# SSD scan: VectorE instead of GpSimd weights x with dt and D

## Chip, cores and metric

One core of a Trainium2 chip runs the whole program. The metric is the device time of one execution in microseconds; the lower the better.

## The reference, cut to what matters

Two layers of a hybrid transformer block on 256 context and 256 latent tokens, width 1024: a modulated norm, one wide projection, three branches (gated linear attention, windowed attention, SSD), a gated merge of the branches, and a mixture of 16 experts. All in float32. The SSD branch has 16 heads of 64 channels, and scans both ways in chunks of 128 tokens:

```
y_intra = einsum('btsh,bsh,bshp->bthp', cb * decay, dtc, xc)      # decay = exp(cum[t] - cum[s]), causal
y_inter = einsum('bthn,bhpn->bthp', cc_h, h) * exp(cum)
...
y = y_f + flip(y_b) + ssd_d * xs
```

`xc` is x after convolution and SiLU, `dtc` the step size dt of each token and head, `ssd_d` the number D of each head. The change concerns who multiplies x with dt (once for each direction) and x with D.

## The kernel before

The kernel is written engine by engine: each engine has its own list of instructions in program order, and semaphores order them between engines. The first layer works on four tiles of 128 tokens, the second layer's scan on the two latent tiles.

The scan of a layer (`pe_scan`, the inner functions of `dve_ssd`, a loop of `pool_layer`) goes tile by tile; a tile has 8 steps k (two directions, four groups of four heads). Over the whole scan the steps are numbered kq = 8q + k. One step is a pipeline:

- TensorE `spread` (L909): four matmuls that broadcast the summed decays of four heads into one of three PSUM banks.
- VectorE `diff` (L1700, the difference, then L1703, the clamp at zero).
- ScalarE (L1459): exp.
- VectorE `decay` (L1710): the product with the masked C B product `cbm`, into one of two buffers `mm`.
- TensorE `within` (L923): four products of `mm` with the weighted x in `xw[q % 2][d]`, summed in PSUM.

On TensorE the order of step kq is spread(kq), then a group of another projection where one is due, then within(kq - 2). The projection groups (`fills`, matmuls of L862) stand in the first layer behind spread(3) and spread(7) of each tile, in the second layer, which has six groups on 16 steps, behind the steps 2, 5, 7, 10, 13 and 15. A projection group's input in `ring` is loaded by SP's queue.

On VectorE the order of step k of a tile is diff(k), then decay(k - 1); at k = 0 of every tile but the first `evacuate` (L1717) of the tile before stands in its place, which adds the PSUM sums to `ys`; decay(7) ends the tile. Before the 8 steps of a tile stand the two mask products (L1729, L1730) that make `cbm` from TensorE's L933. Ahead of the loop VectorE makes the weights `wd` (L1688, L1690).

GpSimd makes `xw` (x times dt, L694, once for each direction) and `ys` (x times D, L697) for each tile. It starts when `wd` is ready and works through the tiles in order; as there are two pairs of `xw`, it waits from the third tile on until the products of the tile two before are done. After all tiles it weights x for the state updates (L706) and scales the branches. TensorE's first product of a tile waits for the tile's three operations (semaphore `pool_x`), and so does `evacuate`.

Of the kernel before, what the change touches and what calls it, by code (L numbers as in the profile page):

```python
# [8 lines left out]
ALU = mybir.AluOpType  # L9
# [3 lines left out]
P = 128  # L13
# [4 lines left out]
TT = TOK // P  # L18
# [17 lines left out]
SH, SP = 16, 64  # L36
# [144 lines left out]
def plan():  # L181
# [3 lines left out]
    for l in range(NL):  # L185
        for kind, index, owner in plan_layer(l)[1]:
            block = BLOCK[kind](index) if kind in BLOCK else (kind, 0)
            if (owner, block) not in load_of:
# [30 lines left out]
               "small_in": 16 * 3, "cols_in": 16, "bias_in": 64, "mod_saved": 64, "tok_zero": 16, "x_saved": 16, "row_saved": 16, "tok_got": 16,  # L219
               "x_again": 16 * (TT + 2), "tok_put": 16 * 2 * TT, "y_first": 16 * TT, "y_rest": 16 * TT, "rest_in": 48,  # L220
               "modT2_full": 1, "modc2_ready": 1, "merge_acc": 2 * KO, "x_tile": TT, "x_final": TT, "conv_acc": 12, "conv_done": 12, "ct_full": 10, "ct_done": 10,
               "pool_x": 3 * TT, "wx_ready": 6, "upd_full": 6, "s_ready": 6, "inter_full": 6, "inter_done": 6, "yt_full": 4 * TT}
FIRST_LAYER.update({sem: len(names.split()) for sem, names in STEPS.items()})
FIRST_LAYER.update({n: 2 * first for n, first in NORMS.items()})
for _names, _n in (
# [7 lines left out]
def build(nc, I, out):  # L233
    loads, groups, find = plan()
    with ExitStack() as ctx:
# [60 lines left out]
        def view(ap, *shape):  # L296
            names = "abcd"[:len(shape)]
            spec = "p (" + " ".join(names) + ") -> p " + " ".join(names)
            return ap.rearrange(spec, **dict(zip(names, shape)))
# [130 lines left out]
        def s(name, l):  # L430
            name, _ = SHARED.get(name, (name, 0))
            key = f"{name}_{l}" if own(name) else name
            if key not in made:
                made[key] = sem(key)
            return made[key]
# [221 lines left out]
        def pool_layer(pool, link, l):  # L657
# [28 lines left out]
                mod_save(pool, l)  # L686
            pool.wait_ge(s("ct_done", l), count("ct_done", l, 10))
            pool.wait_ge(s("w_ready", l), count("w_ready", l, 1))
            for q, t in enumerate(tiles):
                x3 = view(xs[:, t, :], SH, SP)  # L690
                for d in range(2):
                    if q >= 2:
                        pool.wait_ge(s("ymm_done", l), count("ymm_done", l, 8 * (q - 1)))
                    pool.tensor_tensor(view(xw[q % 2][d], SH, SP), x3,  # L694
                                       dt[:, t, d * 16:d * 16 + 16].unsqueeze(2).to_broadcast([P, SH, SP]),
                                       ALU.mult).then_inc(s("pool_x", l), 1)
                pool.tensor_tensor(view(ys[:, t, :], SH, SP), x3,  # L697
                                   Rw("ssd_d").unsqueeze(2).to_broadcast([P, SH, SP]),
                                   ALU.mult).then_inc(s("pool_x", l), 1)
            pool.wait_ge(s("ymm_done", l), count("ymm_done", l, 8 * len(tiles)))  # L700
            for k in range(3):
                for d in range(2):
# [194 lines left out]
        def pe_scan(pe, l):  # L897
            tiles = tiles_of(l)
            pe.wait_ge(s("ct_done", l), count("ct_done", l, 10))

            def spread(q, t, k):
                kq = q * 8 + k
                if kq >= 3:

                    pe.wait_ge(s("diff_done", l), count("diff_done", l, kq - 2))
                d, quad = k // 4, k % 4
                for i in range(4):
                    h = d * 16 + quad * 4 + i
                    ins = pe.matmul(ps[:, SPREAD[kq % 3], i * P:(i + 1) * P],  # L909
                                    da[:, t, h:h + 1].to_broadcast([P, P]), tri[d], start=True, stop=True)  # L910
                ins.then_inc(s("bc_full", l), 1)

            def within(q, t, k):
                kq = q * 8 + k
                d, quad = k // 4, k % 4
                pe.wait_ge(s("m_ready", l), count("m_ready", l, kq + 1))
                if k == 0:
                    pe.wait_ge(s("pool_x", l), count("pool_x", l, 3 * q + 3))
                    if q:
                        pe.wait_ge(s("y_evac", l), count("y_evac", l, q))  # L920
                for i in range(4):
                    h = quad * 4 + i
                    ins = pe.matmul(ps[:, 5 + h // 8, (h % 8) * SP:(h % 8 + 1) * SP],  # L923
                                    mm[kq % 2][:, i * P:(i + 1) * P], xw[q % 2][d][:, h * SP:(h + 1) * SP],
                                    start=(d == 0 and h % 8 == 0), stop=(d == 1), skip_group_check=True)
                ins.then_inc(s("ymm_done", l), 1)
            pe.wait_ge(s("cum_ready", l), count("cum_ready", l, 1))
            steps = []
            for q, t in enumerate(tiles):
                if q:  # L930
                    pe.wait_ge(s("cbm_ready", l), count("cbm_ready", l, q))
                for g in range(2):
                    ins = pe.matmul(ps[:, 2, g * P:(g + 1) * P], bcT[:, g, t * P:(t + 1) * P],  # L933
                                    bcT[:, 2 + g, t * P:(t + 1) * P], start=True, stop=True)
                ins.then_inc(s("cb_full", l), 1)
                for k in range(8):
                    spread(q, t, k)
                    for kind, index in fills(l, q * 8 + k):
                        pe_group(pe, l, kind, index)
                    steps.append((q, t, k))  # L940
                    if len(steps) > 2:
                        within(*steps[-3])
            within(*steps[-2])
            within(*steps[-1])

            pe.wait_ge(s("y_evac", l), count("y_evac", l, len(tiles)))
            pe.wait_ge(s("cbm_ready", l), count("cbm_ready", l, len(tiles)))
            n_inter = 0
            for k in range(4):
                for d in range(2):  # L950
                    b = ORDER[d][k]
                    u = 2 * k + d
                    if k and b in tiles:
                        pe.wait_ge(s("s_ready", l), count("s_ready", l, u - 1))
                        if n_inter:
                            pe.wait_ge(s("inter_done", l), count("inter_done", l, n_inter))
                        for g in range(2):
                            ins = pe.matmul(ps[:, 2 + g, :], bcT[:, 2 + g, b * P:(b + 1) * P],
                                            state[:, d, g * 512:(g + 1) * 512], start=True, stop=True)
                        ins.then_inc(s("inter_full", l), 1)  # L960
                        n_inter += 1
                    if k < 3:
                        if u:
                            pe.wait_ge(s("s_ready", l), count("s_ready", l, u))
                        pe.wait_ge(s("wx_ready", l), count("wx_ready", l, u + 1))
                        for g in range(2):
                            ins = pe.matmul(ps[:, 5 + g, :], b_tm[:, b, g * P:(g + 1) * P],
                                            xw[0][d][:, g * 512:(g + 1) * 512], start=True, stop=True)
                        ins.then_inc(s("upd_full", l), 1)
                        if u < TT:  # L970
                            pe_group(pe, l, "attkv", u)
# [695 lines left out]
        def dve_ssd(dve, link, l):  # L1667
# [43 lines left out]
                                  bc_mid(cbm[:, k // 4, (k % 4) // 2, :], 4), ALU.mult).then_inc(s("m_ready", l), 1)  # L1711
            def evacuate(q, t):
                dve.wait_ge(s("ymm_done", l), count("ymm_done", l, 8 * (q + 1)))
                dve.wait_ge(s("pool_x", l), count("pool_x", l, 3 * (q + 1)))
                for g in range(2):
                    part = ys[:, t, g * 512:(g + 1) * 512]
                    ins = dve.tensor_tensor(part, ps[:, 5 + g, :], part, ALU.add)  # L1717
                ins.then_inc(s("y_evac", l), 1)

            dve.wait_ge(s("mod_saved", l), count("mod_saved", l, 64))  # L1720
            if l == 0:
                dve.wait_ge(s("y_zero", 0), count("y_zero", 0, 16 * XTRA))
            for q, t in enumerate(tiles):
                dve.wait_ge(s("cb_full", l), count("cb_full", l, q + 1))
                cb = view(ps[:, 2, 0:256], 2, P)
                if q:

                    dve.wait_ge(s("m_ready", l), count("m_ready", l, 8 * q))
                dve.tensor_tensor(cbm[:, 0], cb, bc_mid(upper, 2), ALU.mult)  # L1729
                dve.tensor_tensor(cbm[:, 1], cb, bc_mid(lower, 2), ALU.mult).then_inc(s("cbm_ready", l), 1)  # L1730
                dve.wait_ge(s("cbm_ready", l), count("cbm_ready", l, q + 1))
                for k in range(8):
                    diff(q, t, k)
                    if k:
                        decay(q, t, k - 1)
                    elif q:
                        evacuate(q - 1, tiles[q - 1])
                decay(q, t, 7)
            evacuate(len(tiles) - 1, tiles[-1])
            dve.wait_ge(s("y_evac", l), count("y_evac", l, len(tiles)))  # L1740
# [512 lines left out]
```

## Time and profile before

| what | value |
|---|---|
| runs before | 2918.79 us median of 3 (2916.49 to 2918.86) |
| profiled execution, its own time | 2917.48 us |
| its span, first to last instruction | 2915.7 us |
| mean granted TensorE clock | 0.942 of full |
| TensorE matmuls busy | 2631.5 us (90%) |
| VectorE busy | 693.4 us (24%) |
| ScalarE busy | 454.9 us (16%) |
| GpSimd busy | 199.8 us (7%) |
| scan of the first layer | about 229 to 376 us |
| scan of the second layer | about 1866 to 1941 us |

Busy shares are averages over stages with different limits. A stage's limit is read from its own waits and its own timeline. The granted clock of TensorE has two levels, 1.2 and 2.4 GHz, and is given as a share of full speed, 0.50 and 1.00.

### The profile page before, as it was taken

Reading aid. Unit: us, or ns where it says so; the run is one execution under the profiler, and the core shown is the slowest. Engines: PE = TensorE matmul, PEld = TensorE weight load, DVE = VectorE, ACT = ScalarE, POOL = GpSimd, SP = SyncE. Lnnn points to the kernel's source line nnn. Section 1 sums busy time; section 2 is a strip of 40 time slices with the busy share of each in tenths; the row PEclk is TensorE's granted clock in tenths of the full one; section 3 lists DMA queues with packets and bytes.
Section 4 is the critical chain, followed back from the end, with each engine's and each line's share of the span. In section 5 each row is a group of like instructions: output and inputs, shape, how many; then the busy total and the mean of one; then the engine's idle time right before and its main releaser. Section 6 shows DMA issues by size and latency. Waiting matters only on the chain.

```text
span 2915.7 us, 59274 instructions
## 1 busy us (share of the span) xinstructions
PE 2631.5 (90%) x27098; PEld 1601.1 (55%) x27098; DVE 693.4 (24%) x1420; ACT 454.9 (16%) x782; POOL 199.8 (7%) x189
## 2 busy tenths in 40 slices
PE   4898889999989969999999929998999689999995
PEld 2455654555544545666666514764778346666663
DVE  2424564211231320000000044346412300000001
ACT  2111113152200200000000022214240100000000
POOL 2002010003000020000000010110020000000000
PEclk7989999999999879999999959999999789999998
DMA  8431011011173279999999750211314299999994
GB/s 311 172 121 44 30 58 58 25 64 42 59 264 140 88 259 409 406 410 400 406 400 395 288 227 31 74 62 54 116 58 173 87 362 411 411 412 398 396 404 163
DMA packets 143217, 633.54 MB, mean 217 GB/s; under 512 B 13696, under 2 KB 28832, under 8 KB 108288
## 3 DMA queue, kind: packets, MB, share of 16 engines
q1 hardware_dynamic: 114832, 575.17, 50.8%
q0 software_dynamic: 13040, 43.36, 4.2%
q10 hardware_dynamic: 15232, 13.38, 1.3%
q8 instruction: 86, 1.41, 0.2%
q14 instruction: 27, 0.22, 0.0%
HBM read 605.00 MB, written 26.86 MB: 217 GB/s over the span
## 4 chain that ended last, share of the span: by engine, by line
PE 80%; DMA 6%; DVE 6%; issue 5%; ACT 2%; POOL 1%; ACTq 0%; POOLq 0%; DVEq 0%; SPq 0%
PE ps L862 33%; PE ps L1206 22%; PE ps L1231 11%; DMA arena<-in_w 2%; PE ps L1086 1%; PE ps L923 1%; PE ps L909 1%; PE ps L1190 1%; DMA ring<-in_w_mod 1%; PE ps L1110 1%; PE ps L1053 1%; PE ps L1219 1%; DVE hT L1635 1%; DMA ring<-in_w_in 1%; DMA arena<-y_scratch,slot_idx 1%
## 5 line engine op out<-in xcount | busy, mean ns | idle before, releaser
L1206 PE MATMUL ps<-arena,hT 128*32 128x256 f32 x13056 | 718.9, 382 | 6.2 <-DMA arena<-in_w 4.0
L1206 PEld LDWEIGHTS ps<-arena,hT 128*32 128x32 f32 x13056 | 420.3, 111 | 293.2 <-issue 7.8
L862 PE MATMUL ps<-hT,ring 128*128 128x512 f32 (+1 forms) x1280 | 482.8, 530 | 17.0 <-DMA ring<-in_w_in 10.9
L862 PEld LDWEIGHTS ps<-hT,ring 128*128 128x128 f32 x1280 | 244.5, 194 | 214.9 <-issue 183.3
L862 PE MATMUL ps<-ring,hT 128*128 128x512 f32 (+2 forms) x768 | 284.0, 528 | 3.0 <-DVE arena L1985 1.7
L2109 DVE TENSOR_TENSOR hT<-ps,arena 128x768 f32<-128x768 f32 x34 | 32.6, 958 | 1049.4 <-ACT arena L1585 1049.4
L862 PEld LDWEIGHTS ps<-ring,hT 128*128 128x128 f32 x768 | 145.4, 210 | 125.8 <-issue 122.2
L1231 PE MATMUL ps<-arena,hT 128*32 128x256 f32 x3264 | 187.2, 386 | 8.0 <-ACT hT L1589 8.0
L1231 PE MATMUL ps<-xb,hT 128*32 128x256 f32 x3264 | 182.3, 379 | 0.0
L862 PE MATMUL ps<-arena,ring 128*128 128x512 f32 (+1 forms) x512 | 171.3, 496 | 9.7 <-DMA ring<-in_w_br_b 3.7
L1231 PEld LDWEIGHTS ps<-arena,hT 128*32 128x32 f32 x3264 | 104.2, 111 | 78.0 <-issue 12.4
L1231 PEld LDWEIGHTS ps<-xb,hT 128*32 128x32 f32 x3264 | 106.0, 110 | 70.1
L862 PEld LDWEIGHTS ps<-arena,ring 128*128 128x128 f32 x512 | 98.5, 193 | 79.8 <-issue 61.8
L1585 ACT ACTIVATE arena<-ps 128x768 f32<-128x768 f32 x34 | 27.6, 811 | 590.3 <-PE ps L1206 590.2
L771 POOL DMA_INDIRECT hT<-h_scratch,tok_idx x36 | 32.7, 909 | 1045.9 <-PE ps L1190 985.2
L822 PE MATMUL ps<-ring,cond 128*2 128x128 f32 x1536 | 56.9, 316 | 42.9 <-DMA ring<-in_w_mod 38.7
L1914 DVE TENSOR_REDUCE small<-ps 128x1 f32<-128x512 f32 (+1 forms) x48 | 28.9, 603 | 269.4 <-PE ps L1089 178.4
L862 PE MATMUL ps<-ring,arena 128*128 128x512 f32 x192 | 83.3, 593 | 3.1 <-issue 1.8
L1575 ACT ACTIVATE arena<-ps 128x768 f32<-128x768 f32 x34 | 27.6, 812 | 369.9 <-PE ps L1231 369.9
L1381 ACT ACTIVATE arena<-ps 128x512 f32<-128x512 f32 (+1 forms) x54 | 29.7, 550 | 351.0 <-PE ps L862 351.0
L873 PE MATMUL ps<-consts,arena 128*128 128x128 f32 x112 | 22.2, 367 | 63.4 <-DVE arena L1628 49.5
L1190 PE MATMUL ps<-consts,hT 96*128 96x96 f32 x288 | 41.5, 289 | 37.6 <-DMA hT<-h_scratch,tok_idx 37.6
(290 smaller groups left out, 2197.5 us busy)
## 6 DMA issues: line engine op xcount, KB each, us to landing
arena<-in_w SPq DMA_DIRECT2D x170, 2048.0 KB, 10.3
xb<-in_w SPq DMA_DIRECT2D x34, 2048.0 KB, 10.6
ring<-in_w_in SPq DMA_DIRECT2D x30, 2048.0 KB, 8.0
ring<-in_w_mod SPq DMA_DIRECT2D x24, 2048.0 KB, 12.6
y_scratch<-arena ACTq DMA_DIRECT2D x136, 96.0 KB, 7.7
ring<-in_w_br_c SPq DMA_DIRECT2D x4, 2048.0 KB, 9.6
ring<-in_w_out SPq DMA_DIRECT2D x4, 2048.0 KB, 9.1
ring<-in_w_br_a SPq DMA_DIRECT2D x4, 1024.0 KB, 5.2
```

Source lines behind the costliest of these rows:

```text
L771: pool.indirect_dma_start(xg[0:CAP, :], None, h_dram, bass.IndirectOffsetOnAxis(ap=idx, axis=0))\
L822: ins = pe.matmul(ps[q, g["bank"], 0:P], cond[:, k, :], w[:, k, j * P:(j + 1) * P], start=(k == 0), stop=(k == KO - 1))
L862: ins = pe.matmul(dst, left(k), right(k), start=(k == 0), stop=(k == ks - 1))
L909: ins = pe.matmul(ps[:, SPREAD[kq % 3], i * P:(i + 1) * P], da[:, t, h:h + 1].to_broadcast([P, P]), tri[d], start=True, stop=True)
L923: ins = pe.matmul(ps[:, 5 + h // 8, (h % 8) * SP:(h % 8 + 1) * SP], mm[kq % 2][:, i * P:(i + 1) * P], xw[q % 2][d][:, h * SP:(h + 1) * SP] ...
L1053: ins = pe.matmul(dst, a, b, start=(n == 0), stop=(n == len(terms) - 1))
L1086: ins = pe.matmul(ps[:, 4 + n % 2, 0:w], a, kT2[lo:lo + 64, h // 4, 0:w], start=True, stop=(t < 2), skip_group_check=True)
L1190: ins = pe.transpose(ps[:, k // 4, (k % 4) * CAP:(k % 4 + 1) * CAP], xg[0:CAP, k::KO], ident[0:CAP, 0:CAP])
L1206: ins = pe.matmul(ps[32 * q:32 * q + 32, 2 + g, m * 256:(m + 1) * 256], xT[:, k, g * 32:(g + 1) * 32], ex_slot[slot][:, kk, q * 256:(q + 1 ...
L1231: ins = pe.matmul(ps[32 * q:32 * q + 32, 5 + g // 2, (g % 2) * 256:(g % 2 + 1) * 256], hidT[:, g * 2 + odd, q_in * 32:(q_in + 1) * 32], ex ...
L1381: act.activation(dst, ps[:, bank, 0:w], ACT.Copy, scale=scale).then_inc(free["act"], 1)
L2109: dve.tensor_tensor(hid, ps[:, 2:2 + NG32, 256:512], silu_h, ALU.mult).then_inc(s("hid_ready", l), 1)
```

## The change

The loop of GpSimd with L694 and L697 is taken out. VectorE gets a function `weigh(q, t)` with the same three operations on the same operands. It is called once for the first tile ahead of the loop (behind waits for the convolution's last rows), and then inside step k = 4 of each tile, behind diff(4) and decay(3), for the next tile. From the third tile on it waits for the products of the tile two before. The semaphore is renamed from `pool_x` to `x_weighed`, with the same counts.

```diff
@@ pool_layer
             pool.wait_ge(s("w_ready", l), count("w_ready", l, 1))
-            for q, t in enumerate(tiles):
-                x3 = view(xs[:, t, :], SH, SP)
-                for d in range(2):
-                    if q >= 2:
-                        pool.wait_ge(s("ymm_done", l), count("ymm_done", l, 8 * (q - 1)))
-                    pool.tensor_tensor(view(xw[q % 2][d], SH, SP), x3,
-                                       dt[:, t, d * 16:d * 16 + 16].unsqueeze(2).to_broadcast([P, SH, SP]),
-                                       ALU.mult).then_inc(s("pool_x", l), 1)
-                pool.tensor_tensor(view(ys[:, t, :], SH, SP), x3,
-                                   Rw("ssd_d").unsqueeze(2).to_broadcast([P, SH, SP]),
-                                   ALU.mult).then_inc(s("pool_x", l), 1)
             pool.wait_ge(s("ymm_done", l), count("ymm_done", l, 8 * len(tiles)))
@@ pe_scan, within
-                    pe.wait_ge(s("pool_x", l), count("pool_x", l, 3 * q + 3))
+                    pe.wait_ge(s("x_weighed", l), count("x_weighed", l, 3 * q + 3))
@@ dve_ssd
+            def weigh(q, t):
+                x3 = view(xs[:, t, :], SH, SP)
+                if q >= 2:
+                    dve.wait_ge(s("ymm_done", l), count("ymm_done", l, 8 * (q - 1)))
+                for d in range(2):
+                    dve.tensor_tensor(view(xw[q % 2][d], SH, SP), x3, bc(dt[:, t, d * 16:d * 16 + 16], SP), ALU.mult)\
+                        .then_inc(s("x_weighed", l), 1)
+                dve.tensor_tensor(view(ys[:, t, :], SH, SP), x3, bc(Rw("ssd_d"), SP), ALU.mult).then_inc(s("x_weighed", l), 1)
+
             dve.wait_ge(s("mod_saved", l), count("mod_saved", l, 64))
+            dve.wait_ge(s("ct_done", l), count("ct_done", l, 10))
             if l == 0:
                 dve.wait_ge(s("y_zero", 0), count("y_zero", 0, 16 * XTRA))
+            weigh(0, tiles[0])
             for q, t in enumerate(tiles):
...
                     elif q:
                         evacuate(q - 1, tiles[q - 1])
+                    if k == 4 and q + 1 < len(tiles):
+                        weigh(q + 1, tiles[q + 1])
                 decay(q, t, 7)
```

## Rows read from the trace of the kernel before

**Rows 1.** The page: span, and the chain that ended last, by engine.
```profile
span 2915.7 us, 59274 instructions
...
PE 80%; DMA 6%; DVE 6%; issue 5%; ACT 2%; POOL 1%; ACTq 0%; POOLq 0%; DVEq 0%; SPq 0%
```

**Rows 2.** Waits, 222 to 400 us: us in total, times, longest.
```profile
PEld ps L923 <- DVE arena L1710: 20.4, 8, 5.7
...
PE ps L923 <- DVE arena L1710: 18.3, 4, 5.5
```

**Rows 3.** Line L694, all instructions: ns min/median/max.
```profile
L694 POOL TENSOR_TENSOR arena<-xb,small x12: 1893/1900/2082, 228.8 to 1873.6; 128x1024 f32<-128x1024 f32 x12
```

**Rows 4.** GpSimd's timeline, second tile: start us, us, instruction, idle before.
```profile
270.37 3.76 POOL L694 TENSOR_TENSOR arena<-xb,small 128x1024 f32<-128x1024 f32 x2 [29.60 <-PE ps L923]
274.09 2.08 POOL L697 TENSOR_TENSOR arena<-xb,rows 128x1024 f32<-128x1024 f32 x1
```

**Rows 5.** VectorE's timeline, starts of the second and the fourth tile.
```profile
272.25 2.16 DVE L1703 TENSOR_SCALAR arena<-arena 128x512 f32<-128x512 f32 x1
274.33 2.38 DVE L1710 TENSOR_TENSOR arena<-arena 128x512 f32<-128x512 f32 x1
...
347.46 0.43 DVE L1703 TENSOR_SCALAR arena<-arena 128x512 f32<-128x512 f32 x1
347.81 0.68 DVE L1710 TENSOR_TENSOR arena<-arena 128x512 f32<-128x512 f32 x1
```

**Rows 6.** TensorE's timeline, first products of tiles one, two, four, and those behind.
```profile
239.07 1.97 PE L923 MATMUL ps<-arena 128*128 128x64 f32 x8 [5.17 <-DVE arena L1710]
...
250.86 1.00 PE L923 MATMUL ps<-arena 128*128 128x64 f32 x8
...
276.77 1.97 PE L923 MATMUL ps<-arena 128*128 128x64 f32 x8 [5.54 <-DVE arena L1710]
...
288.49 1.00 PE L923 MATMUL ps<-arena 128*128 128x64 f32 x8
...
348.54 1.10 PE L923 MATMUL ps<-arena 128*128 128x64 f32 x8 [2.09 <-DVE arena L1710]
...
357.30 1.00 PE L923 MATMUL ps<-arena 128*128 128x64 f32 x8
```

**Rows 7.** VectorE's timeline, start of the first layer's scan.
```profile
228.29 0.29 DVE L1690 TENSOR_TENSOR small<-small 128x128 f32<-128x128 f32 x1 [0.50 <-ACT small L1449]
231.36 0.42 DVE L1729 TENSOR_TENSOR arena<-ps,consts 128x256 f32<-128x256 f32 x1 [2.77 <-PE ps L933]
...
232.23 0.69 DVE L1700 TENSOR_TENSOR arena<-ps,small 128x512 f32<-128x512 f32 x1
```

**Rows 8.** VectorE's timeline, second tile, k = 5: diff(13) and decay(12).
```profile
292.33 0.69 DVE L1700 TENSOR_TENSOR arena<-ps,small 128x512 f32<-128x512 f32 x1
...
293.40 0.69 DVE L1710 TENSOR_TENSOR arena<-arena 128x512 f32<-128x512 f32 x1
```

**Rows 9.** VectorE's timeline, state update of the second layer, GpSimd idle.
```profile
1970.08 1.22 DVE L1761 TENSOR_TENSOR arena<-arena,small 128x1024 f32<-128x1024 f32 x1
```

**Rows 10.** TensorE's timeline, second tile: within(11) and within(12).
```profile
292.35 1.10 PE L923 MATMUL ps<-arena 128*128 128x64 f32 x8
...
294.24 1.00 PE L923 MATMUL ps<-arena 128*128 128x64 f32 x8
```

**Rows 11.** TensorE's timeline, three pauses in the state updates.
```profile
376.80 1.96 PE L967 MATMUL ps<-arena 128*128 128x512 f32 x4 [2.13 <-POOL arena L706]
...
1941.74 3.65 PE L967 MATMUL ps<-arena 128*128 128x512 f32 x4 [2.13 <-POOL arena L706]
...
1979.33 3.64 PE L958 MATMUL ps<-arena 128*128 128x512 f32 x4 [2.95 <-DVE arena L1749]
```

**Rows 12.** Busy time in a stretch: PE, PEld, DVE, ACT, POOL, granted clock, DMA.
```profile
276.70:281.00 4.30, 4.23 (x17) 3.92 (x18) 1.98 (x5) 0.63 (x1) 0.00 (x0) 0.50 0.00 0
```

**Rows 13.** TensorE's timeline, second layer, the projection group of step 5.
```profile
1883.60 7.03 PE L862 MATMUL ps<-ring,hT 128*128 128x512 f32 x16
```

More of the change, by code:

```diff
@@ L221 @@
                "modT2_full": 1, "modc2_ready": 1, "merge_acc": 2 * KO, "x_tile": TT, "x_final": TT, "conv_acc": 12, "conv_done": 12, "ct_full": 10, "ct_done": 10,
-               "pool_x": 3 * TT, "wx_ready": 6, "upd_full": 6, "s_ready": 6, "inter_full": 6, "inter_done": 6, "yt_full": 4 * TT}
+               "x_weighed": 3 * TT, "wx_ready": 6, "upd_full": 6, "s_ready": 6, "inter_full": 6, "inter_done": 6, "yt_full": 4 * TT}
 FIRST_LAYER.update({sem: len(names.split()) for sem, names in STEPS.items()})
@@ L1713, in evacuate @@
                 dve.wait_ge(s("ymm_done", l), count("ymm_done", l, 8 * (q + 1)))
-                dve.wait_ge(s("pool_x", l), count("pool_x", l, 3 * (q + 1)))
+                dve.wait_ge(s("x_weighed", l), count("x_weighed", l, 3 * (q + 1)))
                 for g in range(2):
```

## Prediction

> **What bounds the kernel now.** I read the page first. TensorE carries 80% of the chain that ended last, VectorE 6% and GpSimd 1% [rows 1], so nothing that is saved on GpSimd counts by itself; only what TensorE waits for does. The change touches one stage of each layer, the scan. Next came the waits of the first layer's scan, 222 to 400 us: the products y (L923) waited 20.4 + 18.3 us, counted once for the weight loads and once for the matmuls, for VectorE's decay product L1710, in a few long waits of up to 5.7 us [rows 2]. Then I put the timelines of GpSimd, VectorE and TensorE side by side and looked at where a tile begins.
>
> There the reader is to see a collision. GpSimd starts weighting the tile after next as soon as a tile's products are done, 270.37 to 276.17 [rows 4], three instructions of 1.9 to 2.1 us [rows 3, 4]. In that time VectorE's clamp L1703 takes 2.16 us and its decay product L1710 2.38 us, where the same two take 0.43 and 0.69 us at the start of the fourth tile, when GpSimd has nothing left [rows 5]. So TensorE starts its first product of a tile after an idle time of 5.54 us, against 2.09 us in the fourth tile [rows 6]. It also starts on the low of its two clock levels: the granted clock is 0.50 (1.2 of 2.4 GHz) over 276.7 to 281 [rows 12]. From that first product to the one behind the next projection group take 11.72 us (276.77 to 288.49), and 8.76 us in the fourth tile (348.54 to 357.30) [rows 6].
>
> **The change, part by part, first layer (four tiles).**
>
> Removed at the start of the scan: GpSimd's six operations. In their place VectorE does three before the loop. It can start them at 228.6, when L1690 ends [rows 7], and the mask products then wait anyway until 231.36 for TensorE [rows 7]. Price of one weighting on VectorE: the trace has the same form, 128x1024 f32 with a broadcast second operand, at L1761: 1.22 us when GpSimd rests [rows 9]. Three are 3.66 us, ending at 232.3, so the masks come 0.9 us late. From the masks to the first difference 0.87 us [rows 7], then difference, clamp, difference, clamp, product at undisturbed spacing: 0.73 + 0.34 + 0.73 + 0.34 + 0.69 = 2.83 [rows 5, 8]. That is 232.3 + 0.9 + 2.8 = 236.0 instead of 239.07: 3.1 us earlier. If the clock holds then, the stretch behind it takes 8.76 and not 11.79 us (239.07 to 250.86) [rows 6]: another 3.0. Together -6.1.
>
> Removed at the starts of the second and third tile: the collision. Each falls to the fourth tile's pattern, 5.54 to 2.09 us of waiting [rows 6] and 11.7 to 8.76 us behind it: -6.4 each, -12.8 for the two. The fourth tile has no collision to lose. Sum so far -18.9 us.
>
> Added at k = 4 of tiles one to three: 3.66 us of VectorE work behind decay(3) and ahead of diff(5). The long idle times of VectorE in a tile lie behind a projection group's 6.9 us on TensorE, and those groups follow spread(3) and spread(7). So the fourth-step group is over when the weightings begin, and they stand in the short-paced part of the tile. In the second tile diff(13) starts at 292.33 and decay(12) ends at 294.09 [rows 8]; TensorE issues the product that needs it at 294.24 [rows 10]. The slack is 0.15 us. Queued behind the weightings on VectorE are diff, clamp and decay; within(12) waits for that decay, and behind it on TensorE stand spread(15) and the next projection group, so nothing fills the gap. The stall is 3.66 us less 0.15, plus some 0.1 us that a product takes more after a wait (1.10 against 1.00 [rows 10]): 3.6 us, three times, +10.8. Bounds: overlapping instructions save 0.08 us each (the clamp of 0.43 us is followed after 0.35 [rows 5]), which makes 3.4; an additional semaphore step makes 3.8. With the bounds +10.2 to +11.4.
>
> One place where page and row part: the Trainium skill's GPSIMD Engine Reference, section 3.1, has VectorE 1.96 times as fast as GpSimd in a two-operand f32 addition. From GpSimd's row of 1.90 us [rows 3] that makes an estimate of 0.97 us, 2.9 for three, and the total some 2.2 us lower. I go by L1761's own row.
>
> The clock. A stall of 3.6 us is new in the middle of a tile. Nearest rows: after 2.95 us idle L958 ran 3.64 us, and after 2.13 us L967 ran 3.65, where the same four matmuls took 1.96 us after 2.13 us elsewhere [rows 11]. So a pause of about 2.1 us has gone both ways, and one of 2.95 us cost 1.7 us. The upper bound is the price behind the 5.5 us pauses, 2.96. Lower bound 0 (the clock holds). I take 2.1 for each of the three, nearer to the row of 2.95: +6.3. And the three starts that now pause for about 2.1 us may lose it too: of three such pauses in the rows one did, at 1.7 [rows 6, 11], so 3 x 1/3 x 1.7 = +1.7; bounds 0 and 5.1.
>
> **Second layer (two tiles).** Its groups fall on other steps (2, 5, 7), and a group stands ahead of the first product. The pre-loop weightings and the chain to the first decay need about 8 us from L1690 on and lie beside the spreads and that group. Those at k = 4 begin when decay(3) is done and have the group of step 5 as cover, 7.03 us from 1883.60 [rows 13], against 3.66 + 0.73 + 0.34 + 0.69 = 5.4 us of VectorE work. Term: 0. Without that cover it would be 3.6.
>
> Everything else: GpSimd's later operations and DMA issues keep their order and triggers (they wait for all products of the scan), SP's queue is untouched, no DMA moves. What follows the scan hangs on it and shifts with it.
>
> **Sum.** -18.9 + 10.8 + 6.3 + 1.7 = -0.1 us. Against the profiled execution's own 2917.48 us (span 2915.7 [rows 1] and 1.8 around it) that is 2917.4; against the median of 2918.79, 2918.7. The profiled execution lies inside the runs shown. I forecast 2918.5.
>
> **Rivals.** The bound for telling a change is 0.2%, 5.8 us: 2913.0 and 2924.6.
>
> 1. Faster: the clock holds in the new stalls. Then -18.9 + 10.8 = -8.1, 2909.4 to 2910.7. For it: two of the three pauses near 2.1 us left the clock high [rows 6, 11]. Against: 3.6 us is longer than the 2.95 us that did not. It decides once two of three stalls keep the clock. Chance 0.17.
> 2. Slower: the clock falls in each pause, the four starts of 2.1 us too, and stays low as long as now. Stalls 3 x (3.6 + 2.96) = 19.7, starts 4 x 1.7 = 6.8: -18.9 + 26.5 = +7.6, about 2926. For it: the present falls all cost 3 us, in the same kind of work. Against: the fourth tile's start did not fall. It decides from about 2.9 us per stall with all starts low. Chance 0.23. The Trainium skill, TensorE: Matmul & The Clock Gate, part 1, says that the same kernel's slow phase differs from run to run, so that a borderline pause may go either way; this trace's three pauses near 2.1 us agree.
> 3. The weightings are hidden at k = 4 because VectorE has more slack than I see: -18.9 + 1.7 = -17, 2901. Against: 0.15 us of slack [rows 8, 10]. Chance 0.04.
> 4. GpSimd was not what slowed VectorE, and the starts stay as they are: +10.8 + 6.3 = +17, 2935. Against: the fourth tile without GpSimd [rows 4, 5]. Chance 0.02.
> 5. VectorE's weightings are faster than L1761, up to twice GpSimd's speed: 3 x 0.7 less, 2916. Chance 0.04.
>
> The forecast has 0.5. Its own range, clock terms between, is 2913 to 2925. Over all cases 2909 to 2927 holds eight in ten. Faster: 0.03 of the forecast, 0.13 of rival 1, all of 3: 0.20. Slower: 0.05 of the forecast, 0.16 of rival 2, all of 4: 0.23. Same: 0.57.
>
> **What the new profile would show.** L1703 at 0.43 and L1710 at 0.69 us throughout the scan; first product of the first tile near 236.0 and idle times before it, and before the first products of tiles two and three, near 2.1 us (right), or still 5 us (rival 4). Three new waits of TensorE for L1710 in the middle of tiles one to three, 3.6 us each (right), none (rival 3). Three VectorE operations per tile at 1.22 us. The granted clock behind the stalls: 0.50 for a few us (forecast, rival 2) or 1.00 (rival 1). Second layer's scan as long as before. The forecast fails most easily in the price of the clock.

## The result, and the profile after

The changed kernel is slower: 2928.66 us median of 6 runs (2926.65 to 2932.90) against 2918.70 (2916.49 to 2921.35), a ratio of 1.0036 with a 95% interval of 1.0023 to 1.0049. The profiled execution took 2926.65 us, 9.2 more than that of before. On another chip the same kernel gave 1.0041 (1.0028 to 1.0055). The forecast was no change, at 2918.5 us; the range given, 2909 to 2927, ends 1.7 us short of the median.

**The page of the changed kernel**, span and chain, as in [rows 1]. Lines have moved: L898 is the spread, L912 the products y, L1689 and L1692 difference and clamp, L1699 the decay product, L1714 and L1716 VectorE's weightings, L851 the projection groups, L956 the state update.
```profile
span 2924.8 us, 59275 instructions
...
PE 80%; DMA 6%; DVE 6%; issue 5%; ACT 2%; POOL 1%; ACTq 0%; POOLq 0%; DVEq 0%; SPq 0%
```
The shares are those of before; a page hides a change of 0.3%. The waits of the first scan, 220 to 410 us (total, times, longest), answer to [rows 2]:
```profile
PEld ps L912 <- DVE arena L1699: 19.1, 11, 3.2
...
PE ps L912 <- DVE arena L1699: 16.5, 7, 3.0
```
The longest wait fell from 5.7 to 3.2 us, but there are now 7 instead of 4: many shorter ones.

**VectorE's timeline**, the start of the scan and the third tile (start, us, instruction), answering to [rows 5, 7, 8]:
```profile
225.16 2.35 DVE L1714 TENSOR_TENSOR arena<-xb,small 128x1024 f32<-128x1024 f32 x2
227.43 1.22 DVE L1716 TENSOR_TENSOR arena<-xb,rows 128x1024 f32<-128x1024 f32 x1
...
269.90 0.43 DVE L1692 TENSOR_SCALAR arena<-arena 128x512 f32<-128x512 f32 x1
270.25 0.68 DVE L1699 TENSOR_TENSOR arena<-arena 128x512 f32<-128x512 f32 x1
...
285.10 2.35 DVE L1714 TENSOR_TENSOR arena<-xb,small 128x1024 f32<-128x1024 f32 x2
287.37 1.22 DVE L1716 TENSOR_TENSOR arena<-xb,rows 128x1024 f32<-128x1024 f32 x1
288.50 0.68 DVE L1689 TENSOR_TENSOR arena<-ps,small 128x512 f32<-128x512 f32 x1
289.22 0.43 DVE L1692 TENSOR_SCALAR arena<-arena 128x512 f32<-128x512 f32 x1
289.57 0.69 DVE L1699 TENSOR_TENSOR arena<-arena 128x512 f32<-128x512 f32 x1
```
The collision is gone: clamp and decay product take 0.43 and 0.68 us at the second tile's start too. The weightings hold back the next difference by 3.4 us (285.10 to 288.50).

**TensorE's timeline**: products y behind a pause, and the first product behind the projection group that follows. They answer to [rows 6, 10, 11].
```profile
233.32 1.10 PE L912 MATMUL ps<-arena 128*128 128x64 f32 x8 [1.19 <-DVE arena L1699]
...
242.08 1.00 PE L912 MATMUL ps<-arena 128*128 128x64 f32 x8
...
290.31 1.10 PE L912 MATMUL ps<-arena 128*128 128x64 f32 x8 [3.02 <-DVE arena L1699]
291.25 1.62 PE L898 MATMUL ps<-consts,small 128*128 128x128 f32 x8
292.67 8.24 PE L851 MATMUL ps<-ring,hT 128*128 128x512 f32 x16
300.74 1.00 PE L912 MATMUL ps<-arena 128*128 128x64 f32 x8
...
308.80 1.97 PE L912 MATMUL ps<-arena 128*128 128x64 f32 x8 [2.09 <-DVE arena L1699]
...
320.84 1.00 PE L912 MATMUL ps<-arena 128*128 128x64 f32 x8
...
349.62 1.93 PE L912 MATMUL ps<-arena 128*128 128x64 f32 x8 [2.09 <-DVE arena L1699]
...
361.70 1.00 PE L912 MATMUL ps<-arena 128*128 128x64 f32 x8
...
381.30 3.75 PE L956 MATMUL ps<-arena 128*128 128x512 f32 x4 [2.23 <-POOL arena L695]
```
The pauses have the lengths that were expected, 3.02 us in the middle of a tile and 2.09 at a start. What follows them has not. A product, a spread, a group and the way to the next product take 8.76 us at full clock (233.32 to 242.08; also 348.54 to 357.30 of [rows 6]). Here they take 12.04 us from 308.80 and 12.08 from 349.62. The granted clock in such a stretch, as in [rows 12]:
```profile
308.80:312.40 3.60, 3.60 (x17) 3.60 (x18) 1.58 (x3) 0.64 (x2) 0.00 (x0) 0.50 0.00 0
```
What a pause costs in clock can thus be read as the time between those two products less 8.76 us. That measure runs through all that follows. A pause of TensorE ahead of a tile's first product is called a start below, one in the middle of a tile a stall.

**The second layer's scan** is where nothing was expected. First mask product and first state update, before and after:
```profile
1867.76 0.71 PE L933 MATMUL ps<-arena 128*128 128x128 f32 x4
```
```profile
1876.44 0.71 PE L922 MATMUL ps<-arena 128*128 128x128 f32 x4
...
1950.52 3.65 PE L956 MATMUL ps<-arena 128*128 128x512 f32 x4 [2.23 <-POOL arena L695]
```
1867.76 to 1941.74 [rows 11] is 73.98 us, 1876.44 to 1950.52 is 74.08.

**Behind the first scan**, in the state updates, nothing was expected either. TensorE's timeline before and after, to the first projection group behind them (the updates' start in the kernel before is the 376.80 of [rows 11]):
```profile
408.67 3.30 PE L967 MATMUL ps<-arena 128*128 128x512 f32 x4 [1.86 <-DVE arena L1765]
411.77 2.30 PE L958 MATMUL ps<-arena 128*128 128x512 f32 x4
...
423.43 15.39 PE L862 MATMUL ps<-ring,hT 128*128 128x512 f32 x32
```
```profile
384.85 4.81 PE L851 MATMUL ps<-ring,hT 128*128 128x256 f32 x16
...
416.13 1.98 PE L956 MATMUL ps<-arena 128*128 128x512 f32 x4 [1.86 <-DVE arena L1767]
417.95 1.88 PE L947 MATMUL ps<-arena 128*128 128x512 f32 x4
...
431.39 15.79 PE L851 MATMUL ps<-ring,hT 128*128 128x512 f32 x32
```
The kernel before keeps the clock at the first update (1.96 us) and loses it 32 us later (3.30 and 2.30). The changed kernel loses it at the first update, 3.75 us and 4.81 for the group behind it, and keeps it later (1.98 and 1.88). From the first update to that group it is 46.6 us before and 50.1 us after: 3.5 us more.

### The profile page after: what moved, and what is told of

It reads as the page before. It is cut to its first block, busy times and chain, and to the rows that moved or that the text cites. A ratio compares the mean times of both kernels' runs of the same rounds, so it can differ in the third digit from the quotient of the medians.

```text
span 2924.8 us, 59275 instructions
## 1 busy us (share of the span) xinstructions
PE 2641.6 (90%) x27098; PEld 1608.7 (55%) x27098; DVE 696.2 (24%) x1438; ACT 454.7 (16%) x782; POOL 164.1 (6%) x171
## 4 chain that ended last, share of the span: by engine, by line
PE 80%; DMA 6%; DVE 6%; issue 5%; ACT 2%; POOL 1%; ACTq 0%; POOLq 0%; DVEq 0%; SPq 0%
PE ps L851 33%; PE ps L1195 22%; PE ps L1220 11%; DMA arena<-in_w 2%; PE ps L1075 1%; PE ps L912 1%; PE ps L898 1%; PE ps L1179 1%; DMA ring<-in_w_mod 1%; PE ps L1099 1%; PE ps L1042 1%; PE ps L1208 1%; DVE hT L1624 1%; DMA ring<-in_w_in 1%; DMA arena<-y_scratch,slot_idx 1%
## 5 line engine op out<-in xcount | busy, mean ns | idle before, releaser
L851 PE MATMUL ps<-hT,ring 128*128 128x512 f32 (+1 forms) x1280 | 481.4, 529 | 16.9 <-DMA ring<-in_w_in 10.8
L851 PEld LDWEIGHTS ps<-hT,ring 128*128 128x128 f32 x1280 | 244.1, 194 | 213.8 <-issue 182.3
L851 PE MATMUL ps<-ring,hT 128*128 128x512 f32 (+2 forms) x768 | 289.0, 535 | 3.0 <-DVE arena L1987 1.7
L851 PEld LDWEIGHTS ps<-ring,hT 128*128 128x128 f32 x768 | 148.1, 213 | 129.1 <-issue 125.2
L851 PE MATMUL ps<-arena,ring 128*128 128x512 f32 (+1 forms) x512 | 170.1, 494 | 10.6 <-DMA ring<-in_w_br_b 4.4
L851 PEld LDWEIGHTS ps<-arena,ring 128*128 128x128 f32 x512 | 98.0, 192 | 80.0 <-issue 61.1
L851 PE MATMUL ps<-ring,arena 128*128 128x512 f32 x192 | 83.3, 593 | 3.1 <-issue 1.8
```

What stands on the lines that cost most here:

```text
L851: ins = pe.matmul(dst, left(k), right(k), start=(k == 0), stop=(k == ks - 1))
```

## The experiments

Two theories. The clock: each of the many pauses is followed by several us at 1.2 GHz, and this, not the wait itself, is what the forecast had too small. The rival: VectorE is simply too full, and its added work costs wherever it stands. A second question runs along, whether one profile of each kernel is typical.

**The kernels again, in other executions.** No edit.

> The changed kernel once more, on the chip of the next three, so that they can be compared with it. Both theories: 2926 to 2932 us, ratio to the kernel before 1.003 to 1.005. In its profile the theory of the clock expects that again nearly every pause of TensorE of 2 us and more in the first layer's scan (three of 3.0 us, three or four of 2.1 us) is followed by a granted clock of 0.50; the rival theory, that the first profile caught an unlucky execution, expects two or three of the seven.

> The changed kernel, profiled in a third execution. Its scan took 152.6 and 146.4 us in the two profiles so far, 136.4 us with the pauses filled. Theory (each of six pauses loses the clock more often than not, for 1.6 to 3.3 us): 146 to 155 us, stalls of 3.02 us with at least two of three losing it, starts of 2.09 us with one to three. Rival (the first profile was an exception): below 146 us.

> The kernel before, profiled in another execution. Its first profile kept the clock at the fourth start (2.09 us pause) and in the pause of 2.13 us behind the scan. Theory (those were lucky, such a pause loses the clock more often than not): one or both fall here; scan from the first mask product to the first state update 146 to 150 us. Rival (the kernel before keeps it there as a rule): neither falls, 146.3 us.

> The same in a third execution; the same expectations of both. The three pauses of 5.2 to 5.5 us fall in every execution by either theory.

Measured: 2927.27 us (6 runs, before 2917.04) for the changed kernel, with profiled executions of 2919.14 and 2920.28 us; the kernel before took 2918.37 and 2912.87. The clock's price of each pause of the first scan, with its length in brackets; the scan, from the first mask product to the first state update; and the same with the state updates, up to the projection group behind them:

| execution | pauses in order: clock lost, us | sum | scan | scan and updates |
|---|---|---|---|---|
| before, first profile | (5.17) 3.0, (5.54) 3.0, (5.54) 2.9, (2.09) 0 | 8.9 | 146.3 | 192.92 |
| before, second | (5.34) 1.8, (5.54) 2.3, (5.54) 2.6, (2.09) 0 | 6.7 | 144.2 | 192.98 |
| before, third | (5.17) 3.0, (5.54) 2.9, (5.54) 2.9, (2.09) 0 | 8.8 | 146.2 | 192.84 |
| changed, first profile | (1.19) 0, (3.02) 3.2, (2.09) 1.6, (3.02) 1.7, (2.09) 3.3, (3.02) 3.0, (2.09) 3.3 | 16.1 | 152.6 | 202.65 |
| changed, second | (1.18) 0, (3.02) 1.6, (2.09) 0, (3.02) 1.7, (2.09) 1.6, (3.02) 1.7, (2.09) 3.3 | 9.9 | 146.4 | 196.41 |
| changed, third | (1.19) 0, (3.02) 1.6, (2.09) 0, (3.02) 1.7, (2.09) 1.6, (3.02) 1.7, (2.09) 3.3 | 9.9 | 146.3 | 196.38 |

Every pause of 3.02 us lost clock, nine of nine. Of the starts with 2.09 us seven of nine did in the changed kernel, and the one of the kernel before in none of three. So each expectation on the kernel before was half right. The fourth start keeps the clock as a rule, not by luck. The pause behind the scan lost it in the second profile (update and group behind it took 2.42 and 4.89 us, against 1.96 and 3.62) and kept it in the third. The theory of the changed kernel's third profile held at its lower edge, with all three stalls and two of three starts falling and 146.3 us. From the timelines of the third profiles, changed kernel and kernel before, the last start:
```profile
346.94 1.97 PE L912 MATMUL ps<-arena 128*128 128x64 f32 x8 [2.09 <-DVE arena L1699]
```
```profile
346.95 1.10 PE L923 MATMUL ps<-arena 128*128 128x64 f32 x8 [2.09 <-DVE arena L1710]
```
The same pause of 2.09 us at the same place costs 3.3 us in one kernel and nothing in the other. The last column is the steadiest: 192.8 to 193.0 us in the kernel before, while its scan alone varies by 2 us. The change costs 9.7 us there in the first profile and 3.5 us in the other two. Those two executions, 2919 and 2920 us, are the lowest of the changed kernel's 13 runs; the first, at 2926.65, is near the medians, which are 10 us above the kernel before. What the unprofiled runs lost, and where, no trace shows.

**Repeats in the pauses.** TensorE repeats the matmuls of its next spread into the same bank while it waits; VectorE's order and the waits stay. `again(q, t, k, n)` issues the four matmuls of spread(q, t, k) n times, without a semaphore at their end.
```diff
+            def again(q, t, k, n):
+                kq = q * 8 + k
+                pe.wait_ge(s("diff_done", l), count("diff_done", l, kq - 2))
...
                     steps.append((q, t, k))
+                    if l == 0 and k == 2:
+                        again(q, t, 3, (1, 2, 2, 2)[q])
+                    if l == 0 and k == 6 and q + 1 < len(tiles):
+                        again(q, t, 7, 3)
```


> The changed kernel, with TensorE repeating the matmuls of its next spread in the pauses of the first layer's scan (once at the first start, twice at the three other starts, three times in each stall in the middle of a tile); the repeats write the same values again and end before the awaited product. Theory of the clock (of the changed kernel's scan 7.7 us are low clock behind the stalls and 8.2 us low clock behind the starts): waits end when they did, the products and groups behind them at full clock, 16 us less than the changed kernel, 2913 us. Rival (the clock is a bystander, VectorE's pace sets the time): 2927 to 2931 us.

Measured: 2909.19 us (12 runs), ratio 0.9974 (0.9963 to 0.9985) on the chip where the changed kernel had 1.0041: 18.1 us less. Its timeline at the second tile's stall and the next start:
```profile
287.63 1.10 PE L921 MATMUL ps<-arena 128*128 128x64 f32 x8 [0.33 <-DVE arena L1712]
...
289.51 7.03 PE L851 MATMUL ps<-ring,hT 128*128 128x512 f32 x16
296.38 1.00 PE L921 MATMUL ps<-arena 128*128 128x64 f32 x8
...
304.45 1.10 PE L921 MATMUL ps<-arena 128*128 128x64 f32 x8 [0.31 <-DVE arena L1712]
```
The awaited products come 3.2 us late as before, but 287.63 to 296.38 is 8.75 us: full clock. The scan took 136.4 us, and all seven prices are 0; in its profile that is 9.9 to 16.1 us less than in the three of the changed kernel. VectorE's work is unchanged and 18 us are gone, 2 more than expected, so the rival falls for that part.

**Repeats in the stalls in the middle of a tile alone**: the first condition above taken out.

> The changed kernel with the repeats in the three stalls in the middle of a tile alone, none at the starts. With repeats in both places the kernel took 18 us less than the changed one. Theory A (a fall costs by its own place: stalls 3 x 3, starts 3 x 2 to 3): 9 to 12 us less than the changed kernel, 2915 to 2918 us. Theory B (a low phase behind a stall is what brings down the clock at the next start): 15 us or more of the 18 are won, 2912 us or less.

Measured: 2915.57 us (11 runs), 0.9995 (0.9984 to 1.0006). Against 1.0041 that is 0.0046, 13 us of the 18 to 20 (0.0067); the remaining 0.0021, 6 us, came with the repeats at the starts. It lies between the two theories. The profile leans to B: with the stalls filled the three starts of 2.09 to 2.10 us cost 0, 0 and 1.7 us, where they cost 8.2 and twice 4.9 in the changed kernel. But this is one profile, and the kernel with the weightings at k = 3 below, which has no stalls at all, speaks against B: its starts cost 6.4 us. Whether a filled stall spares the next start is not shown.

**Repeats in the kernel before**: the same function, `again(q, t, 3, (5, 5, 5, 2)[q])` at k = 2.

> The kernel before (GpSimd weights, and slows VectorE at the starts of the first three tiles), with TensorE repeating the matmuls of its next spread in the pauses at the starts of the first layer's tiles: five times in the three of 5.2 to 5.5 us, twice in the fourth of 2.1 us. Waits stay as long. It measures how much of the collision's price of 18.9 us is the clock. Theory (three falls at 3.0 us, and the fourth start now and then): 9 to 11 us less than the kernel before, 2907 us. Rival (the clock is no part of the price): as before, 2917 us.

Measured: 2913.05 us (11 runs), 0.9983 (0.9974 to 0.9992): 5.9 us less, where 9 to 11 were expected. Its scan is 137.6 us, 8.7 shorter than in the first profile, and no pause in it costs clock. With the state updates it is 187.6 us, 5.3 less than the 192.9 of the kernel before: behind the scan 3.4 us are lost again, and what is left is near the 5.9 of the medians. The first of the updates:
```profile
367.30 3.10 PE L978 MATMUL ps<-arena 128*128 128x512 f32 x4 [2.13 <-POOL arena L706]
```
It took 1.96, 2.42 and 1.96 us in the three profiles without repeats. So a fall spared in one place can be followed by one at a later pause.

**The weightings one step earlier**, behind decay(2), where VectorE waits for the spread behind a projection group.
```diff
-                    if k == 4 and q + 1 < len(tiles):
+                    if k == 3 and q + 1 < len(tiles):
                         weigh(q + 1, tiles[q + 1])
```


> The weightings of the next tile one step earlier, at k = 3 behind decay(2): there VectorE waits anyway for the spread behind a projection group of 6.9 us. Theory (three stalls of 3.2 us and the clock behind them are the loss of the middle of a tile): no stall in the middle of a tile, 17.7 us less than the changed kernel, 2911 us; the pauses of 2.1 us at the starts stay and keep costing clock. Rival (VectorE's added work costs wherever it stands, by its sum of 3.4 us a tile): no more than the clock is won, 2920 us or more.

Measured: 2905.17 us (6 runs), 0.9961 (0.9947 to 0.9975): 22 us less than the changed kernel, where 17.7 were expected, and 12 less than the one before. No stall is left in the middle of a tile. The starts cost 1.6, 1.7 and 3.1 us of clock, and the scan took 133.0 us, 13.3 to 19.5 less than in the changed kernel's profiles; less the clock's price it is 126.6 us. The second layer's scan stayed at 74.08 us, so the gain is the first layer's:
```profile
269.38 1.53 PE L912 MATMUL ps<-arena 128*128 128x64 f32 x8 [2.09 <-DVE arena L1699]
...
279.78 1.00 PE L912 MATMUL ps<-arena 128*128 128x64 f32 x8
```

**No weightings but the first tile's**, on either engine. The other tiles' are left out, so this kernel does not compute the reference; it only measures what they cost.
```diff
-                    if k == 4 and q + 1 < len(tiles):
-                        weigh(q + 1, tiles[q + 1])
...
-                                    mm[kq % 2][:, i * P:(i + 1) * P], xw[q % 2][d][:, h * SP:(h + 1) * SP],
+                                    mm[kq % 2][:, i * P:(i + 1) * P], xw[0][d][:, h * SP:(h + 1) * SP],
```


> Leaves out the weightings of all tiles but the first, on both engines (the products use the first tile's weighted x, and x itself is added in place of x times D). Theory: what hidden weightings cost, nothing; within 1 us of the kernel with the weightings at k = 3, 2911 us. Rival (weightings cost 3.4 us a tile wherever they stand): 10 us faster than the kernel with k = 3.

Measured: 2905.41 us (6 runs), 0.9965 (0.9951 to 0.9979), the same as with all weightings at k = 3, where the rival had 10 us less. The profiles say it more sharply. The scan took 129.9 us, of which the clock cost 1.6, 1.7 and 0 us at the starts; less that price it is 126.6 us, as with the weightings at k = 3. At that place nine VectorE instructions of the first layer cost nothing at full clock; at k = 4 the same nine cost 22 us in the medians. The rival is out.

**The evacuation later**: the weightings at k = 3, and the tile before is evacuated at k = 1, behind decay(0).
```diff
                     if k:
                         decay(q, t, k - 1)
-                    elif q:
+                    if k == 1 and q:
                         evacuate(q - 1, tiles[q - 1])
```


> The weightings at k = 3 (2905 us), and at a tile's start VectorE does difference, clamp and decay(0) first and evacuates the tile before behind them, so that TensorE waits only for the evacuation. Pause at a start 1.2 instead of 2.09 us: 3 x 0.9 = 2.7 us less. Theory (pauses of 2.1 us cost 1.9 us of low clock each on the mean, shorter ones none): another 5.8, together 8.5 us less than with k = 3, 2897 us. Rival (the low clock at the starts has nothing to do with the pause's length): 2902 us.

> The same with one repeat of a spread in each of the four pauses at the starts of the first layer's tiles. Theory (a pause of 1.2 us costs no clock, so there is nothing left to save): within 1 us of the kernel without repeats, 2897 us. Rival (the clock still falls in pauses of 1.2 us): 3 to 5 us less.

Measured: 2902.52 us (5 runs), 0.9945 (0.9932 to 0.9959), and with one repeat in each start's pause 2897.63 us (5 runs), 0.9933 (0.9919 to 0.9946). The first is the rival's number, 2902, not the theory's 2897. The pause is 1.42 us, not 1.2, and it still lost the clock once in three in the profile; the repeats took that away:
```profile
265.53 1.42 PE L912 MATMUL ps<-arena 128*128 128x64 f32 x8 [1.42 <-DVE arena L1706]
...
275.90 1.00 PE L912 MATMUL ps<-arena 128*128 128x64 f32 x8
```
```profile
265.22 1.08 PE L921 MATMUL ps<-arena 128*128 128x64 f32 x8 [0.53 <-DVE arena L1717]
...
273.95 1.00 PE L921 MATMUL ps<-arena 128*128 128x64 f32 x8
```
265.53 to 275.90 is 10.37 us, 265.22 to 273.95 is 8.73. The theory that a pause below 2 us is free of it failed here, though such pauses fell less often than those of 2.09 us with the weightings at k = 3, which fell three times in three, in one profile each. The two intervals of the ratio overlap; that the repeats gain is seen in the profile, and in the medians (4.9 us) not beyond doubt.

**Repeats behind the scan as well**, two of the last spread in each layer, ahead of the wait for GpSimd. With `read=1` the repeats wait until the last difference has read the bank.
```diff
             within(*steps[-1])
+            again(len(tiles) - 1, tiles[-1], 7, 2, read=1)
```


> The kernel with the weightings at k = 3, the later evacuation and the repeats, with two more repeats of the last spread behind the last product of each layer's scan, where TensorE waits 2.2 us for GpSimd and nearly always loses the clock (the update behind it took 3.75 in place of 1.96 us, and the group behind that 4.7 in place of 3.6). Theory: 3 us of the first layer and 1.7 of the second, 4 to 5 us less than without, 2893 us. Rival (what the clock loses there is lost again at the next pause anyway): 2897 us.

Measured: 2898.41 us (6 runs), 0.9935 (0.9921 to 0.9950): no gain in the runs' time. The update now runs at full clock, and the fall comes 32 us later:
```profile
355.20 1.96 PE L968 MATMUL ps<-arena 128*128 128x512 f32 x4 [0.39 <-POOL arena L695]
...
387.08 2.68 PE L968 MATMUL ps<-arena 128*128 128x512 f32 x4 [1.86 <-DVE arena L1779]
389.55 2.93 PE L959 MATMUL ps<-arena 128*128 128x512 f32 x4
```
Without these repeats those two took 1.98 and 1.88 us (at 389.33 and 391.15). The fall moved as the rival said, but not all of the gain went with it: from the first mask product to the projection group behind the updates the profile has 173.34 us in place of 175.05, and 119.63 in place of 122.21 in the second layer, 4.3 us less together. The intervals of the two medians are wide enough to hide that, so between theory and rival nothing is decided.

## Why the prediction was wrong, step by step

**Start of the scan, -6.1.** Held: the first product stood 4.58 us behind the first mask product instead of 8.56, 4.0 us earlier. 3.1 were expected; the gates' projection took 5.2 us in place of 3.65 in that execution, so the weightings, done at 228.65, lay wholly beside it. The pause that is left is 1.19 us, not about 2.1, and cost no clock in any profile, so 3.0 us came back. Together -7.0.

**Second and third start, -6.4 each.** The wait held to the hundredth, 5.54 to 2.09 us. The clock that should come back with it, 3 us each, did not: in the first profile the starts lost 1.6 and 3.3 us again.

**Stalls at k = 4, 3 x 3.6.** Right in place and cause, slightly large: 3.02 us idle, and 3.3 us of delay, just under the lower bound of 3.4, as the three weightings took 3.4 us together and not 3.66. Their clock was priced at 2.1 us each and cost 1.6 to 3.2: 7.9 us in the first profile and 5.0 in the others, where 6.3 were forecast. That term was about right. The estimate from the Trainium skill's GPSIMD Engine Reference, section 3.1, was 0.97 us for one; L1716 took 1.22 us, so the measurement decides against that estimate.

**Second layer, 0.** Held, 73.98 against 74.08 us.

**At full clock the scan went nearly by the sum.** The two kernels with all pauses filled scanned in 137.6 us (before) and 136.4 us (changed): -1.1 us, where the full-clock terms of the prediction give -10.0 + 10.8 = +0.8.

**The clock is the step that failed, in two terms.** What the sum took off for three falls, 8.9 us, was about right: 8.9, 6.7 and 8.8 us in three profiles.

The first term is that of the starts, "3 x 1/3 x 1.7" = 1.7 us. They cost 8.2, 4.9 and 4.9 us. The term took the three pauses near 2.1 us in the profile of before for tosses of a coin, and left out the fourth start, which had kept its clock. In the changed kernel seven of nine such starts lost it, the fourth in three of three, for 3.3 us each time.

The second was put at nothing: "What follows the scan hangs on it and shifts with it." The state updates got longer, 50.1 us in all three profiles of the changed kernel against 46.6, 48.7 and 46.6. Behind a pause of 2.23 us the first update took 3.75 us in place of 1.96.

With the first profiles the account closes. Starts 6.5 us more than forecast, updates 3.5 more, the clock behind the stalls 1.6 more, and the full-clock terms 1.9 less make +9.7 on a forecast of nothing; 9.7 was measured over scan and updates. For the other two profiles the same terms give +3.4, and 3.5 was measured.

Rival 2 is the nearest, at about 2926 us where the median is 2928.7; it was given 0.23. It had the fall at the fourth start, and its 19.7 us for the stalls and 6.8 for the starts stand against 17.7 and 8.2 in the first profile. But the agreement is in part luck: the first start did not fall, rival 2 too had nothing behind the scan, and in the other two profiles one start kept the clock and the clock in the scan cost 9.9 us, nearer to the forecast's 8.0 than to the rival's 15.7.

Left open: why the fourth start keeps its clock in every profile of the kernel before and loses it in every one of the changed kernel, with the same 2.09 us of pause. Stalls alone are not the reason: with the weightings at k = 3, without stalls, it lost 3.1 us, and without weightings 0, in one profile each. The Trainium skill, TensorE: Matmul & The Clock Gate, part 1, says that the slow phase at the start of one kernel differs between its runs. Behind the pauses of this kernel the table agrees for the size (1.6 or 3.2 us at the first stall), while the fourth start went the same way each time. The prediction took three pauses of one execution as agreeing with this; they could not show it, as they are different pauses and not different runs. That falls shift from one pause to another is seen in the profiles, behind the scan above all: filling the pause there moved the fall to a later one. By what rule they do is not shown.

## What to carry to other kernels

Where TensorE sets the time, count its pauses and not only their sum: taking one of 5.2 us down to 1.2 and two of 5.5 down to 2.1, and adding three of 3.0, gained 1 us at full clock, and lost 10 us of 2918 with the clock as it was granted. Follow the stretch beyond the last pause that the change touches, too: in one profile a third of the loss lay behind the scan, in the two others all of it. Put work that moves to another engine where that engine waits for TensorE anyway: one step of difference in the order, from k = 4 to k = 3, turned +0.4% into -0.4%. A pause that can't be removed can be filled with repeated matmuls, but check the next pauses, as a spared fall may come there; and profile a kernel more than once before a single row near the edge is taken for its habit.

## What the runs showed of the hardware

The granted clock fell behind pauses of TensorE as short as 1.42 us (10.37 us for a stretch of 8.73) and stayed up behind one of 2.09 us in three of three profiles of another kernel; in the scan of the two kernels a fall cost 1.6 to 3.3 us. VectorE was held up while GpSimd weighted x: the clamp of 0.43 us took 2.16, the product of 0.69 us 2.38 [rows 5], and both were back at 0.43 and 0.68 once GpSimd rested. Five repeated spreads in a pause of 5.5 us of TensorE did not delay the product behind them: it was still waited for 1.1 us.
